# A hybrid decoder block on eight cores: projections and delta rule merged head by head

## The chip, the cores and the metric

The program runs on the 8 cores of one Trainium2 chip. All cores run the same instructions on different data: each owns 128 of the 1024 tokens and works on a window of the sequence that ends with its own tokens. Nothing is exchanged between cores. The time is the device time of the slowest core in microseconds (us); lower is better.

The engines of a core: PE (matmuls; PEld is its weight load, which overlaps), DVE (vector), ACT (scalar, activations), POOL (GpSimd) and SP, which here only issues DMAs. Each runs its own instructions in program order and waits on semaphores.

## What is computed

```
hn = modulate(rms_norm(h, norm_mix_gain[l]), sh_m, sc_m)     # 1024 channels, 1024 tokens
u, qkv, z, b, a = jnp.split(hn @ w_in[l], splits, axis=-1)   # 256 | 3*768 | 768 | 6 | 6
qkv = silu(causal_depthwise_conv(qkv, conv_w))               # width 4
q, k = l2_normalize(q) * 128 ** -0.5, l2_normalize(k)        # 6 heads of 128
# chunked delta rule per head; (eye + lower) is inverted per chunk, then in order of chunks:
def step(state, inp):
    v_new = u_c - w_c @ state
    o_c = (q_c * exp(g_c)) @ state + qk_c @ v_new
    state = state * exp(g_last) + (k_c * exp(g_last - g_c)).T @ v_new
y_gdn = rms_norm(o, o_gain) * silu(z);  y_pool = pool_mixer(u, ...)
h = h + gt_m * (concat(y_pool, y_gdn) @ w_out)
h = h + gt_f * ((silu(gate) * up) @ w_down)      # gate, up = hn2 @ w_gate_up, 2816 wide
return rms_norm(h, norm_final_gain)
```

The kernel uses chunks of 128 tokens, so a core's window has 8 chunks. Keys and values are needed for the whole window; queries, z and u only for the last 128 tokens and a short look-back. Columns of w_ada (16 MB) are summed on DVE into the modulation vectors.

## The kernel before

It has five stages, one after the other.

1. Start: x is normalised and modulated into `hn_hi` and `hn_lo` (a float32 split in two, for three-term products), and the k tiles of heads 0 and 1 are projected.
2. Projections: a list `STREAM` of weight tiles of 512 KB. SP loads `w_raw` into 3 buffers (it waits for `s_proj`, three tiles back), ACT makes `w_hi` (L768), POOL `w_lo` (L636), PE multiplies. A k or v tile ("kv", 12 of them) covers the window and is 48 matmuls of 512 columns (L1531); a q or u tile is 24 matmuls of 132 or 144 columns (L1566), a z tile 6 of 512 columns or as many columns in twelve (L1553). DVE runs the convolution of a k or v tile in 4 passes over 1024 columns (L1045, L1049), ACT its silu (L790) and, for keys, the square (L793), and PE sums the squares with 8 matmuls of one column (L1574, `key_norms`). DVE also takes 32 `ada_piece`s (L1111, L1115). All keys and values land in `kv`, 48 KB per partition.
3. Delta rule: it starts when the last projection and its silu are done. The 8 chunks are taken in pairs, all 6 heads at once. For a chunk: key products (L1668) times a decay matrix; the inverse of the triangular matrix by doubling, first inside 32x32 blocks and then over halves (`level_x`, ACT copies, `level_y`, DVE `level_t`; L1713), and meanwhile the recurrence of the two chunks before (`k_state`, DVE `rhs`, `v_new`, ACT copy, `state_delta`, DVE `state`). `keep_clock` issues matmuls without a use (L1459) where PE would wait.
4. Output: `own_sums` and the norms, y transposed, the output projection against `wo` (L1834), the gated residual and the second norm.
5. FFN: 22 tiles of w_gate_up and 11 of w_down, 1 MB each, in a ring of 6 and 3 buffers.

The order on each engine is written out by hand; the same loop nest stands in every engine's program. In before the nest of stage 3 is `for c0 in range(0, NCH, 2)` with `pair = (c0, c0 + 1)`.

## Time and profile before

| | |
|---|---|
| median of 3 runs | 653.17 us (651.27 to 654.75) |
| profiled execution | 648.69 us, span of its slowest core 647.1 us |
| spans of the eight cores | 632.3 to 647.1 us |
| mean granted clock of the cores | 0.913 to 0.928 |
| PE, DVE, ACT, POOL busy in the span | 540.3, 386.1, 212.4, 238.1 us |

### The profile page before, as it was taken

How to read it: one execution, taken by the hardware profiler on the slowest of the kernel's cores; microseconds unless marked ns; L12 is line 12 of the kernel's file. 1: busy time of each engine (PE TensorE's matmuls, PEld its weight loads, DVE VectorE, ACT ScalarE, POOL GpSimd, SP SyncE). 2: the span in 40 equal slices, each digit the busy share in tenths (PEclk: the TensorE clock that was granted, in tenths of full speed). 3: DMA queues.
4: the chain of work that ended last, by engine and by line, in shares of the span. 5: the costliest groups of instructions: out<-in, count | busy, mean ns of one | idle time of the engine just before them, and what ended most of it. 6: DMA issues, size and time to landing. Idle time of an engine off the chain costs nothing.

```text
span 647.1 us, 14960 instructions; the slowest of 8 cores (632.3 to 647.1 us)
## 1 busy us (share of the span) xinstructions
PE 540.3 (84%) x6055; PEld 419.4 (65%) x6055; DVE 386.1 (60%) x641; ACT 212.4 (33%) x304; POOL 238.1 (37%) x137
## 2 busy tenths in 40 slices
PE   0766887998999999498779989989878669999983
PEld 0344657887888788386548667676657237877772
DVE  0688737667755687576556537547424446975642
ACT  1533422232322123115140151141044016665750
POOL 7354243321223446158081070040006400736582
PEclk9999797796899899889997999999879788999998
DMA  8958323344434255813000000000245355599920
GB/s 237 332 167 235 94 66 110 118 131 130 133 129 128 100 198 192 237 31 104 4 4 3 4 4 4 4 2 5 76 188 196 138 218 202 204 351 329 370 105 32
DMA packets 18232, 85.98 MB, mean 133 GB/s; under 512 B 2100, under 2 KB 2804, under 8 KB 12916
## 3 DMA queue, kind: packets, MB, share of 16 engines
q1 hardware_dynamic: 17312, 83.70, 38.5%
q10 hardware_dynamic: 628, 1.25, 0.8%
q8 instruction: 49, 0.80, 0.5%
q0 software_dynamic: 224, 0.08, 0.2%
q14 instruction: 19, 0.16, 0.1%
HBM read 84.49 MB, written 0.52 MB: 131 GB/s over the span
## 4 chain that ended last, share of the span: by engine, by line
PE 55%; DVE 15%; issue 10%; ACT 7%; DMA 7%; POOL 4%; ACTq 0%; DVEq 0%; SPq 0%; POOLq 0%
PE ps L1531 15%; PE ps L1713 7%; PE ps L1668 7%; PE ps L1459 5%; PE ps L1875 4%; PE ps L1566 4%; DVE ps L1004 4%; DMA w_raw<-w_in 3%; DMA g_raw<-w_gu 2%; POOL d_lo L717 2%; PE ps L1574 2%; PE ps L1834 2%; PE ps L1895 2%; ACT Um L897 2%; PE ps L1674 2%
## 5 line engine op out<-in xcount | busy, mean ns | idle before, releaser
L636 POOL TENSOR_TENSOR w_lo<-w_raw,w_hi 128x1024 fp32r<-128x1024 f32 x26 | 66.5, 2559 | 124.1 <-ACT w_hi L768 123.9
L717 POOL TENSOR_TENSOR d_lo<-d_raw,d_hi 128x2048 fp32r<-128x2048 f32 x11 | 56.8, 5168 | 113.1 <-ACT d_hi L866 113.1
L1459 PE MATMUL ps<-ones,tri 128*128 128x512 bf16 x222 | 61.3, 398 | 15.8 <-ACT xsq L763 6.9
L768 ACT ACTIVATE w_hi<-w_raw 128x1024 fp32r<-128x1024 f32 x26 | 27.4, 1057 | 136.4 <-DMA w_raw<-w_in 136.4
L1409 DVE TENSOR_TENSOR g_lo<-g_raw,g_hi 128x2048 fp32r<-128x2048 f32 x20 | 57.6, 2906 | 19.3 <-ACT g_hi L861 19.3
L1531 PE MATMUL ps<-hn_hi,w_lo 128*128 128x512 f32 x160 | 55.0, 427 | 8.6 <-POOL w_lo L636 8.6
L1531 PE MATMUL ps<-hn_lo,w_hi 128*128 128x512 f32 x160 | 52.6, 412 | 0.0
L1531 PE MATMUL ps<-hn_hi,w_hi 128*128 128x512 f32 x160 | 51.5, 404 | 0.0
L1115 DVE SCALAR_TENSOR_TENSOR ada_acc<-ada_w,cols,ada_acc 128x1024 f32<-128x1024 f32 x28 | 45.0, 1607 | 8.4 <-DMA ada_w<-w_ada 5.9
L1049 DVE SCALAR_TENSOR_TENSOR acc<-ps,cols,acc 128x1023 f32<-128x1023 f32 (+2 forms) x36 | 46.1, 1281 | 4.1 <-DVE acc L1049 0.5
L885 ACT ACTIVATE Xq<-ps 128x192 f32<-128x192 f32 x40 | 13.2, 331 | 102.6 <-PE ps L1713 102.6
L861 ACT ACTIVATE g_hi<-g_raw 128x2048 fp32r<-128x2048 f32 x20 | 37.9, 1915 | 19.7 <-DMA g_raw<-w_gu 19.7
L1531 PEld LDWEIGHTS ps<-hn_hi,w_lo 128*128 128x128 f32 x160 | 31.9, 203 | 17.6 <-issue 11.4
L1459 PEld LDWEIGHTS ps<-ones,tri 128*128 128x128 bf16 x222 | 19.3, 101 | 35.5 <-issue 23.2
L1875 PE MATMUL ps<-g_lo,h2n_hi 128*128 128x512 f32 x88 | 35.7, 406 | 3.8 <-DVE h2n_lo L1403 2.6
L651 POOL TENSOR_TENSOR slg_hi<-tri,gl_hi 128x768 fp32r<-128x768 f32 x8 | 12.4, 1550 | 71.5 <-PE ps L1618 64.4
L1531 PEld LDWEIGHTS ps<-hn_lo,w_hi 128*128 128x128 f32 x160 | 32.3, 202 | 7.3
L1531 PEld LDWEIGHTS ps<-hn_hi,w_hi 128*128 128x128 f32 x160 | 31.9, 199 | 7.2
L1713 PEld LDWEIGHTS ps<-Tq,NA 32*32 32x32 f32 x1728 | 20.9, 106 | 22.1 <-issue 21.9
L1875 PE MATMUL ps<-g_hi,h2n_hi 128*128 128x512 f32 x88 | 35.3, 401 | 0.0
L1875 PE MATMUL ps<-g_hi,h2n_lo 128*128 128x512 f32 x88 | 35.2, 400 | 0.0
L1713 PE MATMUL ps<-Xq,Uq 32*32 32x32 f32 x1632 | 25.4, 194 | 11.5 <-issue 11.1
(255 smaller groups left out, 1169.7 us busy)
## 6 DMA issues: line engine op xcount, KB each, us to landing
g_raw<-w_gu SPq DMA_DIRECT2D x22, 1024.0 KB, 10.4
ada_w<-w_ada SPq DMA_DIRECT2D x32, 512.0 KB, 6.4
w_raw<-w_in SPq DMA_DIRECT2D x26, 512.0 KB, 4.7
d_raw<-w_down SPq DMA_DIRECT2D x11, 1024.0 KB, 7.3
ada_mw<-w_adam SPq DMA_DIRECT2D x8, 1024.0 KB, 11.4
hn_f<-x_t SPq DMA_DIRECT2D x8, 512.0 KB, 10.5
wo<-w_out SPq DMA_DIRECT2D x1, 4096.0 KB, 15.0
gate_m<-b_ada ACTq DMA_DIRECT2D x1, 512.0 KB, 5.5
```

The costliest lines, as they stand in the source:

```text
L636: g.tensor_tensor(w_lo[t % WS][:, :, :], w_raw[t % WS][:, :, :], w_hi[t % WS][:, :, :].bitcast(F32), ALU.subtract).then_inc(s_wlo, 1)
L717: g.tensor_tensor(d_lo[j % DS][:, :, :], d_raw[j % DS][:, :, :], d_hi[j % DS][:, :, :].bitcast(F32), ALU.subtract).then_inc(s_dlo, 1)
L768: a.activation(w_hi[t % WS][:, :, :], w_raw[t % WS][:, :, :], ACT.Copy).then_inc(s_whi, 1)
L861: a.activation(g_hi[h % GS][:, :, :], g_raw[h % GS][:, :, :], ACT.Copy).then_inc(s_ghi, 1)
L1049: last = v.scalar_tensor_tensor(out=dst[:, back:SEQ], in0=src[:, 0:SEQ - back], scalar=conv_col(j, HEADS + n), in1=dst[:, back:SEQ], op0=A ...
L1115: v.scalar_tensor_tensor(out=ada_acc[:, :], in0=ada_w[q % AW][:, :], scalar=ccol, in1=ada_acc[:, :], op0=ALU.mult, op1=ALU.add).then_inc(s ...
L1409: v.tensor_tensor(g_lo[h % GS][:, :, :], g_raw[h % GS][:, :, :], g_hi[h % GS][:, :, :].bitcast(F32), ALU.subtract).then_inc(s_glo, 1)
L1459: t_.matmul(ps[:, b, :], tri[:, :].bitcast(BF16)[:, 0:P], ones[:, :].bitcast(BF16).unsqueeze(1).to_broadcast([P, 2, 2 * P]), start=True, s ...
L1531: last = t_.matmul(ps[:, bank + b, :], w[t % WS][:, k, :], h[:, k, b * HALF:(b + 1) * HALF], start=(k == 0 and i == 0), stop=(k == KT - 1 ...
L1668: last = t_.matmul(ps[:, b, n * P:(n + 1) * P], lhs(h), rhs(h), start=True, stop=True)
L1713: return t_.matmul(ps[row:row + size, b, col:col + size], lhs, rhs, start=True, stop=True)
L1875: last = t_.matmul(ps[:, 2 + j % 3, :], h[:, k, :], w[g % GS][:, n, :], start=(k == 0 and i == 0), stop=(k == KT - 1 and i == 2))
```

## The change

Stages 2 and 3 become one. After the k tiles of heads 0 and 1, there are six periods, one per head. Period h projects the tiles in `PERIODS[h]`, cut into granules ("slots": three matmuls of 512 columns for a k or v tile, six of 132 for q). Behind a slot PE may run one step of the batch of head h (21 steps: decay matrix, key transposes, key products, the inverse for all 8 chunks at once, value transposes) and one of the recurrence of head h-1 (23 steps, three per chunk). `BATCH_AT` names the slot of each batch step; recurrence steps are spread evenly. Head 5's recurrence follows alone, with `keep_clock`, pool mixer, and the output projection of the first seven tiles of y between its steps; only the last tile is left behind it.

Other parts:
- The convolution's first tap moves from DVE to ACT (`current_tap`); three taps stay on DVE.
- `key_norms` on PE goes. ACT copies the transposed keys to `Kt` and squares them in PSUM with an accumulator, per chunk (`keys`); POOL takes the roots per head.
- `kdec` scales the ACT copy `v_new` (into `Wm`) instead of all keys on DVE; the POOL products with `rkt` go into the DVE operation that forms `NA`.
- One head's keys, values and inverse are held, not six. ACT alternates exp (decay) and silu (q, v, k) in each period.
- `wo` is loaded in two halves, the first before the last period ends. The FFN's first loads move: d0, g0 and g1 when the last values are transposed, g2 and then g3 and d1 when the last two heads' outputs are ready, g4, g5 and d2 after the output projection; before, d0 to g5 all stood ahead of it.

```diff
-STREAM = [("kv", 0), ("kv", 1)] + SMALL_AFTER[0] + SMALL_AFTER[1]
+GRANULES = {"q": 4, "u": 4, "k": 16, "v": 16, "z": 2}
+PERIODS = [[("q", 0), ("v", 0), ("k", 2), ("q", 1)], [("v", 1), ("k", 3), ("q", 2)],
+           [("v", 2), ("k", 4), ("q", 3)], [("v", 3), ("k", 5), ("q", 4)],
+           [("v", 4), ("q", 5)] + [("z", i) for i in range(HEADS)],
+           [("v", 5), ("u", 0), ("u", 1)]]
+SLOTS = [[(item, g) for item in items for g in range(GRANULES[item[0]])] for items in PERIODS]
...
+BATCH_STEPS, REC_STEPS = 21, 23
+BATCH_AT = [[0, 16, 17, 18, 19, 21, 22, 23, 24, 25, 26, 27, 28, 29, 30, 31, 33, 34, 36, 37, 39]]
+BATCH_AT += [[0, 1, 2, 4, 6, 8, 9, 11, 12, 14, 15, 17, 18, 20, 21, 23, 25, 27, 28, 30, 32]] * 3
...
+    return [r + 1 for r in range(REC_STEPS) if h and r * n // REC_STEPS == slot]
...
+ADA_AT = [[22, 26, 30, 38]] + [[3, 6, 9, 12, 23, 26, 29, 31]] * 3 + [[3, 6, 9, 12], []]
...
+            def current_tap(m):
...
+                a.activation(flat(dst[:, :, :]), bank2(b), ACT.Copy,
+                             scale=cols[:, col:col + 1]).then_inc(s_tap, 1)
...
+            def keys(h, hf):
+                act.wait_ge(s_ktr, 2 * h + hf + 1)
+                ch.link(a.activation(flat(Kt[h % 2][:, four(hf), :]), ps[:, k_bank(hf), :],
+                                     ACT.Copy))
+                for c in range(4 * hf, 4 * hf + 4):
+                    part = chunk(k_bank(hf), c)
+                    last = a.activation(part, part, ACT.Square,
+                                        accum_out=ssq[:, NCH * h + c:NCH * h + c + 1])
+                last.then_inc(s_kcp, 1)
...
-                keep_clock(b, {LEVELS - 2: 2, LEVELS - 1: 3}.get(lv, 2))
-                for h in range(HEADS):
+                for c in range(NCH):
...
-            for c0 in range(0, NCH, 2):
-                pair = (c0, c0 + 1)
...
+            def batch(h, s):
+                if s == 0:
+                    values(h - 1, 1)
+                elif s in (1, 4):
+                    decay_args(h, s // 4)
+                elif s in (2, 3):
+                    keys(h, s - 2)
+                elif s in (5, 6):
+                    key_products(h, s - 5)
+                elif s == 7:
+                    query_product(h)
+                elif s == 20:
+                    values(h, 0)
+                elif s % 2 == 0:
+                    level_x(h, (s - 6) // 2)
+                else:
+                    level_y(h, (s - 7) // 2)
...
+            for h in range(HEADS):
+                for slot, (item, g) in enumerate(SLOTS[h]):
+                    project(item, g)
...
+                    for r in rec_steps(h, slot):
+                        recurrence(h - 1, r)
+                    for s in batch_steps(h, slot):
+                        batch(h, s)
...
+            values(HEADS - 1, 1)
+            for r in range(1, REC_STEPS + 1):
+                recurrence(HEADS - 1, r)
...
+                if 17 <= r < 20:
+                    for b in range(2):
+                        out_project(r - 16, b)
```

How PE's rows stand at the middle of the inverse, before. `Tq`, `NA` are operands of `level_x`, `Xq`, `Uq` of `level_y`; `x24` is 24 blocks, six heads times four; `Um` and `Rm` are `v_new` of all six heads, `ones,tri` is `keep_clock`.

```order
L1459 MATMUL ps<-ones,tri 128x512 x7
L1713 MATMUL ps<-Tq_165,NA_163 32x32 x24
L1674 MATMUL ps<-ident,kv 128x128 x6
L1713 MATMUL ps<-Xq_168,Uq_166 32x32 x24
L1713 MATMUL ps<-Xq_169,Uq_167 32x32 x24
L1668 MATMUL ps<-Rm,Um_148 128x128 x6
```

The same place now, in period 1 (slots 14 to 16). `hn`, `w_lo`, `w_hi` are a slot of v tile 1; the single matmuls with `Um` and `Kt` are steps of head 0's recurrence.

```order
L1580 MATMUL ps<-hn_hi,w_lo_116 128x512
L1580 MATMUL ps<-hn_lo,w_hi_119 128x512
L1580 MATMUL ps<-hn_hi,w_hi_119 128x512
L1776 MATMUL ps<-Rm,Um_146 128x128
L1698 MATMUL ps<-Xq,Uq 32x32 x32
L1580 MATMUL ps<-hn_hi,w_lo_116 128x512
L1580 MATMUL ps<-hn_lo,w_hi_119 128x512
L1580 MATMUL ps<-hn_hi,w_hi_119 128x512
L1781 MATMUL ps<-Wm,Kt_144 128x128
L1698 MATMUL ps<-Tq,NA 32x32 x32
L1636 MATMUL ps<-ada_acc,ones 128x512
```

Between `level_y` and the next `level_x` there is now one slot of projection, and the matmuls without a use are gone.

DVE in the second half of period 1. `Tq`, `Uq` are the inverse, `va` the convolution of v tile 1, `Sm` and `Rm` the recurrence of head 0, `gate_m` a modulation row.

```order
L1159 TENSOR_TENSOR gate_m<-ps,gate_m 128x512
L1284 SCALAR_TENSOR_TENSOR Sm<-Sm,el,ps 128x128
L1216 COPY_PREDICATED Tq<-lmask,ps 128x256
L1239 STREAM_TRANSPOSE Uq<-Tq 128x256
L1079 SCALAR_TENSOR_TENSOR va<-ps,cols,va 128x1021
L1272 SCALAR_TENSOR_TENSOR Rm<-ps,neg,Vb_161 128x128
L1216 COPY_PREDICATED Tq<-lmask,ps 128x256
L1239 STREAM_TRANSPOSE Uq<-Tq 128x256
L1146 TENSOR_SCALAR ada_acc<-ada_w_106,cols 128x1024
L1284 SCALAR_TENSOR_TENSOR Sm<-Sm,el,ps 128x128
```

Before, the convolutions and ada pieces stood in stage 2 and these short steps in stage 3; now a short step that PE waits for can stand behind an operation over 1024 columns.

ACT at the start of period 1: `Wm` is the recurrence's copy, `NA` the exponential, `qT` the silu of q tile 1, `Kt` and `ssq` the keys.

```order
L872 ACTIVATE Wm<-ps,kdec 128x128
L781 ACTIVATE w_hi_120<-w_raw_114 128x1024
L836 ACTIVATE NA<-ps 128x512
L823 ACTIVATE qT<-acq_125 128x128
L825 ACTIVATE acq_125<-qT 128x128
L841 ACTIVATE Kt_145<-ps 128x512
L845 ACTIVATE ps,ssq<-ps 128x128 x4
L872 ACTIVATE Wm<-ps,kdec 128x128
L841 ACTIVATE Kt_145<-ps 128x512
```

The recurrence's copies now stand behind five operations on the keys.

Of the kernel before, what the change touches and what calls it, by code (L numbers as in the profile page):

```python
# [14 lines left out]
F32 = mybir.dt.float32  # L15
# [51 lines left out]
ADA_PIECES = [3, 3, 2] * 3 + [5, 3, 0]  # L67
# [30 lines left out]
def build_program():  # L98
# [126 lines left out]
    kv = at("kv", KV0, [NCH, NKV, P])  # L225
# [3 lines left out]
    acc = [at(f"acc{s}", ACC0 + 4 * KB * s, [NCH, P]) for s in range(2)]  # L229
# [10 lines left out]
    y = at("y", ADA + 4 * KB, [KT, P])  # L240
    qsq = at("qsq", ADA + 5 * KB, [HEADS, P])
    yT = at("yT", ADA + 8 * KB, [KT, P])
    xo = at("xo", ADA + 12 * KB, [D])

    def temps(name, n, off, free=(HEADS, P)):
        size = 4 * free[0] * free[1]
        return [at(f"{name}{s}", off + size * s, list(free)) for s in range(n)]

    HSZ = 4 * HEADS * P  # L250
    Kd, Vb, Um = (temps(n, 4, H0 + 16 * KB + 4 * HSZ * i) for i, n in enumerate(("Kd", "Vb", "Um")))
    Sm, Rm, QD, om = (at(n, H0 + 16 * KB + (12 + i) * HSZ, [HEADS, P])
                      for i, n in enumerate(("Sm", "Rm", "QD", "om")))
    rkt = [at("rkt0", ROWS + 12 * KB, [HEADS, P]), at("rkt1", ADA + 8 * KB, [HEADS, P])]
    slg_hi, slg_lo = (at(n, W0 + i * HSZ, [HEADS, P], F32R)
                      for i, n in enumerate(("slg_hi", "slg_lo")))
    Em, NA = (temps(n, 2, W0 + 2 * HSZ * (i + 1)) for i, n in enumerate(("Em", "NA")))
    Tq, Uq, Xq = (temps(n, 2, W0 + 6 * HSZ + HSZ // 2 * i, (HEADS, Q))
                  for i, n in enumerate(("Tq", "Uq", "Xq")))
    Th, Xh = (temps(n, 2, W0 + 6 * HSZ + 3 * HSZ // 2 + HSZ * i, (HEADS, 2 * Q))  # L260
              for i, n in enumerate(("Th", "Xh")))
    gdn_row = at("gdn_row", W0 + 10 * HSZ, [HD])
    psc_row = at("psc_row", W0 + 10 * HSZ + 512, [POOL_W])
# [19 lines left out]
    d_off = [H0, KV0, KV0 + 16 * KB]  # L283
# [12 lines left out]
    with ctx:  # L296
# [20 lines left out]

# [1658 lines left out]
```

## Rows read from the trace of the kernel before

**Rows 1.** Windows: the five stages of core 0, engines' busy time, clock, DMA

```profile
core 0: us, PE busy (x) PEld busy (x) DVE busy (x) ACT busy (x) POOL busy (x), PEclk, DMA share, GB/s
0.00:94.30 94.30, 58.07 (x241) 38.41 (x241) 56.69 (x103) 30.84 (x30) 44.64 (x50) 0.93 0.65 194
94.30:290.00 195.70, 179.76 (x858) 153.26 (x859) 130.45 (x158) 52.81 (x61) 69.33 (x29) 0.87 0.42 135
290.00:499.00 209.00, 181.85 (x4476) 138.73 (x4475) 113.63 (x307) 59.06 (x142) 63.15 (x44) 0.95 0.14 47
499.00:533.40 34.40, 22.95 (x65) 10.99 (x65) 15.38 (x27) 5.06 (x19) 8.21 (x4) 0.83 0.44 169
533.40:647.10 113.70, 97.71 (x418) 77.97 (x418) 69.97 (x49) 64.60 (x55) 52.79 (x11) 0.95 0.64 227
```

**Rows 2.** Chain that ended last, in order of time: start us, us, what

```profile
132.98 2.76 PE ps L1566 x24
226.98 10.90 PE ps L1531 x48
237.88 1.36 PE ps L1553 x6
250.29 1.69 PE ps L1602 x16
204.57 0.86 PE ps L1594 x2
354.82 0.81 PE ps L1674 x6
357.31 1.53 PE ps L1668 x12
512.34 11.95 PE ps L1834 x24
```

**Rows 3.** Timeline of stage 3: start us, us, engine, operation, records

```profile
362.03 1.21 PE L1713 MATMUL ps<-Xq,Uq 32*32 32x32 f32 x96
485.53 0.88 PE L1713 MATMUL ps<-Um,Xh 64*64 64x64 f32 x12 [0.21 <-ACT Xh L885]
486.34 1.60 PE L1668 MATMUL ps<-Sm,kv 128*128 128x128 f32 x12
487.38 1.67 DVE L1314 SCALAR_TENSOR_TENSOR Rm<-ps,neg,Vb 128x128 f32<-128x128 f32 x6 [0.32 <-PE ps L1668]
488.39 1.71 PE L1668 MATMUL ps<-Rm,Um 128*128 128x128 f32 x12 [0.45 <-DVE Rm L1314]
```

**Rows 4.** Groups by shape, stage 3: count, busy and mean ns, idle before

```profile
L1459 PE MATMUL ps<-ones,tri 128*128 128x512 bf16 x174 | 48.7, 392 | 7.7 <-ACT Um L897 3.5 <-DVE Um L1303 1.9 <-DVE Tq L1290 1.7
L1262 DVE COPY_PREDICATED Tq<-lmask,ps 128x192 f32<-128x192 int16 x32 | 11.3, 353 | 15.6 <-PE ps L1713 15.6
L1298 DVE STREAM_TRANSPOSE Uq<-Tq 128x192 f32<-128x192 f32 x32 | 12.1, 378 | 3.4
```

**Rows 5.** Groups by shape, stage 2

```profile
L1115 DVE SCALAR_TENSOR_TENSOR ada_acc<-ada_w,cols,ada_acc 128x1024 f32<-128x1024 f32 x28 | 45.0, 1607 | 8.4 <-DMA ada_w<-w_ada 5.9 <-DVE irk L1152 0.3 <-DVE beta L1193 0.2
L1049 DVE SCALAR_TENSOR_TENSOR acc<-ps,cols,acc 128x1023 f32<-128x1023 f32 x11 | 14.1, 1283 | 1.1
```

**Rows 6.** Timeline of ACT in stage 2, around a table load

```profile
141.64 1.28 ACT L827 ACT_TABLE_LOAD   x1
142.93 0.24 ACT L827 ACTIVATE sp<-sp 128x48 f32<-128x48 f32 x1
```

**Rows 7.** Windows of 5 us, columns as in rows 1

```profile
455.00:460.00 5.00, 2.97 (x124) 2.13 (x123) 1.80 (x5) 0.66 (x2) 0.00 (x0) 1.00 0.01 3
460.00:465.00 5.00, 4.90 (x102) 3.87 (x102) 2.48 (x8) 0.12 (x1) 0.00 (x0) 0.66 0.14 10
```

**Rows 8.** Timeline of ACT and DVE behind the recurrence

```profile
498.79 0.30 ACT L945 ACTIVATE Vb<-om 128x128 f32<-128x128 f32 x1
498.99 0.19 ACT L945 ACTIVATION_READ_ACCUMULATOR Vb<-om 128x1 f32 x1
504.61 5.98 DVE L1371 SCALAR_TENSOR_TENSOR y<-om,oc,zg 128x128 f32<-128x128 f32 x6
```

More of the change, by code:

```diff
@@ L238, in build_program @@
     cnt = at("cnt", ROWS + 11 * KB, [PT, P])
[L240 to L251, printed above, removed]
@@ new lines, in decay_exp @@
+            def decay_exp(h, hf):
+                act.wait_ge(s_arg, 2 * h + hf + 1)
+                a.activation(flat(NA[:, four(hf), :]), ps[:, other_bank(hf), :],
+                             ACT.Exp).then_inc(s_exp, 1)
+            def keys(h, hf):
[7 more added lines that the diff above has]
+                last.then_inc(s_kcp, 1)
@@ new lines, in keys, with key_products @@
+            def keys(h, hf):
+                if hf:
+                    pe.wait_ge(s_exp, 2 * h + 1)
+                else:
+                    pe.wait_ge(s_kvact, CONVS.index(("k", h)) + 1)
+                    if h:
+                        pe.wait_ge(s_vb, 2 * h)
+                for c in range(4 * hf, 4 * hf + 4):
+                    last = t_.transpose(chunk(k_bank(hf), c), kb[h % 3][:, c, :], ident[:, :])
+                last.then_inc(s_ktr, 1)
+            def key_products(h, hf):
+                if hf:
+                    pe.wait_ge(s_exp, 2 * h + 2)
+                else:
+                    pe.wait_ge(s_kcp, 2 * h + 2)
+                for c in range(4 * hf, 4 * hf + 4):
+                    last = t_.matmul(chunk(other_bank(hf), c), kb[h % 3][:, c, :],
+                                     kb[h % 3][:, c, :], start=True, stop=True)
+                last.then_inc(s_kk, 1)
@@ new lines, in _ @@
+            for h in range(HEADS):
+                for slot, (item, g) in enumerate(SLOTS[h]):
+                    project(item, g)
+                    if (h, slot) == (0, 1):
+                        pe.wait_ge(s_bat, 1)
+                        for cc in range(NCH):
+                            last = t_.matmul(ps[:, 6, cc * BA_ROWS:(cc + 1) * BA_ROWS],
+                                             ba_t[0:2 * BA_ROWS, cc * P:(cc + 1) * P],
+                                             ident_q[0:2 * BA_ROWS, :], start=True, stop=True)
+                        last.then_inc(s_batr, 1)
+                    for r in rec_steps(h, slot):
+                        recurrence(h - 1, r)
+                    for s in batch_steps(h, slot):
+                        batch(h, s)
+                    if slot == 9:
+                        q_norm(h)
+                    if (h, slot) == (0, 14):
+                        decay_sums()
+                    if h in (1, 2) and slot in (15, 19):
+                        gate_half(2 * (h - 1) + (slot - 15) // 4)
+                    if h in (3, 4) and slot == 15:
+                        ffn_columns(h - 3)
```

1396 lines of the change are left out of this document (670 added, 726 removed).

## The prediction

> **What bounds the kernel now.** I read the windows by stage first, then the chain, then the groups and single stretches. The windows [rows 1] cut the span in five. The start (94.3 us) and the FFN (113.7 us) run almost the same code afterwards; what changes lies between, from 94.3 us to the end of the output projection. That end is 512.34 + 11.95 = 524.3 us [rows 2], so 430.0 us are open to the change. In stage 2 PE is busy for 179.8 of 195.7 us, at a mean granted clock of 0.87; in stage 3 for 181.9 of 209.0 us, at 0.95. But 174 of the matmuls of stage 3 are `keep_clock` [rows 4], useless records of a mean 392 ns that overlap in pairs; the work without them is what counts. DVE is busy for 130.5 and 113.6 us of the same stages, so neither stage alone is near a DVE bound, and stage 3 is a chain between PE, ACT and DVE padded with fillers. The change can win there: projection matmuls replace the fillers.
>
> **The PE work of the merged stage**, at full clock, from the chain's pieces [rows 2]. Projections: ten k or v tiles of 10.90 us = 109.0; eight q and u tiles of 2.76 = 22.1; six z tiles of 1.36 = 8.2; together 139.3. One head's batch and recurrence: 296 blocks of 32x32 (4 levels of 2 x 32, then 16 and 24) at 1.21/48 us [rows 3] = 7.5; 16 blocks of 64x64 at 0.88/6 [rows 3] = 2.3; 33 float32 products of 128x128 (8 key, 1 query, 24 recurrence) at 1.53/6 [rows 2] = 8.4; 16 transposes at 0.81/6 [rows 2] = 2.2; the four decay matmuls and the query norm about 1.1 (four of 512 columns at 10.90/48, and one small). That is 21.5 us, six times 129. Head 5's recurrence and last transposes (24 x 0.255 + 4 x 0.135 = 6.7) fall behind the stage: 122. Four gate halves of 0.86, two column sums of 1.69 and about 2.4 for the ba transposes and decay sums: 9.2. Sum: 271 us. The six `key_norms` and the fillers are in the 430.0 and not in the 271, so nothing more is booked for them.
>
> **DVE beside it.** In a period of h = 1 to 3 PE has 24.5 us of projections, 21.5 of batch and recurrence and about 1.7 of gates: 47 to 48 us. DVE has six convolution passes of 1.28 us and two masks (8.1), eight ada pieces of 1.61 [rows 5] (12.9), four level steps on 256 columns (353 + 378 ns at 192 columns [rows 4], taken as 0.95 us: 3.8), 16 recurrence operations of 0.28 (1.67/6, pipelined) to 0.34 us (5), and 16 us that I sum from the nearest shapes: 8 decay products and 5 query-convolution operations at about 0.34 (4.4), first level (2.8), half copies (2.0), two value products (1.4), small scalars and gates (3), links between dependent operations (2.4). That is 46 us, as much as PE. Neither engine has spare time for the other's delays, and DVE works in order. ACT has about 27 us, summed in the same way (5.1 of it the keys, 5.2 table loads, 7 the weight and convolution copies): it has room, but not at the period's start.
>
> **Where it waits.** A step from PE over DVE and back takes 1.0 us for one head: 0.26 of product, 487.38 - 486.34 - 0.77 = 0.27 until DVE starts, 0.34 of DVE, 0.15 back [rows 3]. The table leaves 36/23 slots, some 2 us, between recurrence steps, and one slot plus perhaps a recurrence step (0.7 to 1.2 us) from `level_y` to `level_x`, which needs about 0.85. Both hold when DVE is free and break when a 1.28 to 1.61 us pass stands ahead. Places with a name: (a) Keys. `keys` puts a copy and four squares on ACT per half, 0.6 + 4 x (0.30 + 0.19) [rows 8] = 2.6 us, two halves in slots 2 to 4, with exponentials and silus beside them; ACT gets about 13 us of work in the first eight slots, PE about 10. 3 us. (b) From `key_products` at slots 8 and 9 to the first `level_x` at slot 12 DVE has 7 us of scalars, products and first level, PE 4.5 us of slots. 3 us. (c) The rest of the period, 3 us for a pass ahead of a short step now and then. So 9 us for each of three periods. Period 0 waits for the softplus chain (ACT exp, ln, exp with table loads, DVE between) at `decay_sums` in slot 14: 8 us, and 4 more at its first levels. Period 4 has four slots fewer and six z tiles, each needing a DMA, an ACT and a POOL pass in three buffers: 11. Period 5 has 24 slots for 21 batch steps: 8. Together 58 us, a fifth over the 271. Below, the bound is nothing (every wait filled); above, it is rival 2.
>
> **Table loads.** In period 1 to 5 ACT goes exp, silu, exp, silu: four loads. The row shows 1.28 us, and the next activation starts 0.01 us behind it [rows 6], so a period pays 5.2 us, included in ACT's 27. The Trainium skill, "ScalarE: Activation LUTs", section "What ACT_TABLE_LOAD costs", speaks against the change: each switch costs the 1283 ns and a drain of about 1380 ns, 2.66 us. By that rule the time would be that of rival 4.
>
> **The end.** Behind the last slot DVE has both pool windows and a value product ahead of head 5's second step: about 7 us. Steps 3 to 15: 13 us, plus 2 for DVE's norms. The five y operations that stand in the middle cost 5.98/6 = 1.0 us each before, beside POOL's tiles [rows 8], 0.34 alone: 4. The transposes of y 1. Steps 16 to 22 each carry two output matmuls of 1.00 us or less (11.95/12 [rows 2], partly at the lower clock; 0.86 at full) and 0.26: 14. Last step 1. Sum 42 to 43. Then one head's norm, one y operation, one transpose, two matmuls: 9 us, where 499 to 524.3 stood for all heads. With 1.2 us ahead of the first slot: 1.2 + 271 + 43 + 9 = 324 against 430.0: 106 us less before any wait. The FFN I leave at its length: three of its first nine tiles load later, but 9 us lie between the output projection and its first matmul, as now (524.3 to 533.4), which take 3 MB. If that cover is gone, it is 3 us.
>
> **The sum.** 106 - 58 = 48 us. The profiled execution took 648.7 us (span 647.1 and 1.6 around it), so 600.7; the median of the runs lies 4.5 higher: **605 us**.
>
> **Rivals.** (1) The waits are mostly hidden, at most 25 us in all: 547 to 572 us. For it: where DVE is free, the table gives each step its latency. Against: DVE has 46 us of 48. (2) The waits stand, and the clock falls too, for the fillers are gone. Where PE was busy for 2.97 of 5 us the clock of the next 5 us was 0.66 [rows 7], that is partly the lower level. If the merged stage gets stage 2's mean, 0.87 [rows 1], 26% of its time is at half speed; that is 0.13/0.87 = 15% of the work, taking twice as long: 0.15 x 271 = 40 us, for 645. Against: projections are dense, and stage 2 lost much of its clock around `key_norms` and single long stalls. The Trainium skill, "TensorE: Matmul & The Clock Gate", section "A second HAM failure mode: psum-queue depth-cycling", says that many short idle times between groups of matmuls make the clock swing between its levels. The pair of windows agrees for one place. (3) Slower: one mechanism, in-order DVE. Some 115 merged recurrence steps and 125 batch steps each wait for DVE or ACT behind a long operation. The 106 us of room are used up at a mean wait of 0.44 us per step; I assume 0.24. If each step met half a 1.6 us pass on average (0.8 us), the time would be 653 - 106 + 192 = 739; at 0.5, 667. For it: DVE's load. Against: only 14 of a period's DVE operations are that long. (4) Table switches cost twice their row, for 15 of the 20 in periods 1 to 5 nothing hides it: 15 x 1.3 = 20 us, for 625; the next activation 0.01 us behind the load [rows 6] speaks against it. (5) Nothing changes: the gain in the fillers is given back exactly; a narrow case between (2) and (3), no mechanism of its own.
>
> **Chances.** Forecast, waits of 30 to 80 us: 0.43, its own range 577 to 627. Rival 1: 0.20. Rival 2: 0.21, 627 to 650. Rival 3: 0.08. Rival 4: 0.05. Rival 5: 0.03. The range 562 to 642 leaves out the better part of rival 1 and the worse of 2, with 3 and 5: 2 in 10. Half a per cent, 3.3 us, is about what a measurement of this kernel can tell from no change: faster 0.89, same 0.03, slower 0.08.
>
> **What the profile will show.** PE's projection groups run from 95 us to about 425 us with the blocks between them, and PE's useful busy time there is near 271 us at full clock. DVE is busy for about 85 to 90% of periods 1 to 3. PE's waits name ACT at the keys (a), DVE's `NA` and first level (b), and the decay sums in period 0. The recurrence of head 5 takes 40 us and the FFN its 108. I am wrong if the periods take under 50 us (waits filled) or over 62, if the clock in them is under 0.93, or if the FFN waits longer for its tiles.

## The result, and the profile after

The changed kernel takes 704.24 us (median of 4 runs, 702.73 to 707.04) against 653.96 us for the kernel before on the same chip: a ratio of 1.0775, 95% interval 1.0712 to 1.0838. 605 us had been forecast, in a range of 562 to 642. So the sign was wrong, and the miss is 99 us.

The windows of core 7 of the changed kernel, to set beside [rows 1]: the start, periods 0 to 5, the tail up to the last output matmul, the stretch up to the FFN, and the FFN. The columns are those of [rows 1].

```profile
core 7: us, PE busy (x) PEld busy (x) DVE busy (x) ACT busy (x) POOL busy (x), PEclk, DMA share, GB/s
0.00:94.30 94.30, 56.59 (x241) 37.33 (x241) 55.33 (x102) 34.18 (x34) 46.70 (x53) 0.95 0.61 194
94.30:162.00 67.70, 55.27 (x826) 43.72 (x827) 34.39 (x67) 22.68 (x52) 17.46 (x12) 0.85 0.15 49
162.00:227.80 65.80, 54.75 (x840) 43.98 (x838) 40.94 (x75) 25.07 (x53) 13.17 (x9) 0.90 0.30 91
227.80:292.70 64.90, 53.45 (x839) 42.61 (x837) 41.38 (x75) 24.79 (x53) 14.19 (x9) 0.92 0.29 91
292.70:357.80 65.10, 53.40 (x850) 43.52 (x850) 40.43 (x74) 24.81 (x53) 14.18 (x9) 0.92 0.29 90
357.80:435.60 77.80, 60.67 (x850) 50.61 (x850) 34.56 (x70) 29.38 (x58) 25.73 (x14) 0.78 0.22 71
435.60:497.10 61.50, 51.66 (x804) 44.20 (x805) 24.61 (x59) 22.20 (x51) 10.01 (x7) 0.75 0.11 40
497.10:563.90 66.80, 46.66 (x161) 25.10 (x161) 30.69 (x54) 8.02 (x26) 19.54 (x8) 0.78 0.37 136
563.90:572.50 8.60, 4.19 (x18) 1.86 (x16) 5.66 (x14) 2.39 (x5) 0.55 (x1) 0.89 0.88 333
572.50:686.00 113.50, 102.92 (x418) 84.17 (x418) 66.00 (x49) 63.24 (x55) 50.82 (x11) 0.85 0.68 234
```

Periods 1 to 3 take 65 us each where 57 had been reckoned, periods 4 and 5 78 and 62, and the tail 67. The granted clock is 0.92 at best and 0.75 in period 5. (Some executions of every one of these programs are some per cent longer, with a lower clock on one die: the ratios here leave them out and the times in us don't, and this profile is of such an execution, with 0.85 in the FFN where the later profiles have 0.95.)

From the records I worked out, for every core, what the merged stage (from the first slot of period 0 to the end of period 5) is made of. A stretch of one granted clock counts its PE time without fillers, times that clock, as work at full clock; the rest of that time is the price of the lower clock; then the time in fillers alone, then the idle time. The numbers are medians over the 8 cores, taken period by period and added, in us (they need not add up exactly). "Tail" is head 5's recurrence up to the last output matmul, "to FFN" what lies between that and the FFN's first matmul.

```
merged stage            length  work at   lower  fillers  idle | tail  to FFN
                              full clock  clock
forecast                  330      271       0       0      58 |   52     9
the changed kernel        405      277      54       0      73 |   67     9
e1 fillers                400      287      28      51      34 |   67     9
e2 short ada              402      277      55       0      69 |   67     9
e3 later products         412      277      62       0      74 |   67     9
e4 no squares             397      276      55       0      66 |   67     9
e5 early norms            377      287      50       0      39 |   67     9
e6 pool behind y          409      276      59       0      73 |   49    16
e7 both                   377      288      50       0      39 |   49    16
e8 both, fillers          378      296      36      28      19 |   49    16
e9 tail order             379      287      54       0      40 |   50     9
e10 ada later             381      287      48       0      44 |   50     9
e11 two loads             402      276      55       0      70 |   67     9
e12 fillers 1 to 3        372      289      43      10      30 |   48     9
e13 split taps            371      289      42       9      31 |   47    10
```

e6 leaves the merged stage as it is and still has 409 where the changed kernel's own profile has 405; the 4 us lie in period 0 (77 against 72). A difference of that size between two rows isn't told from chance, and the ratios decide.

The PE work was forecast to 6 us. The lower clock (54), 15 us more of waits and 15 more of tail are most of the rest.

The same sum for both kernels, from the first slot to the last output matmul (medians over the cores as they are), shows what the merge bought. Before: 420 us, of them 309 work at full clock, 31 for the lower clock, 38 fillers, 44 idle. After: 476 us, of them 302 work, 65, 14 and 94. So 24 us of fillers went, the work fell by 7, and 50 us of idle time and 34 of lower clock came in their place.

What PE waits for in the merged stage, over all six periods of core 7 (engine, line waited for, us in total, times, longest):

```profile
PE ps L1683 <- DVE NA L1204: 23.8, 6, 5.9
PE ps L1781 <- ACT Wm L872: 16.6, 8, 3.2
PE ps L1763 <- DVE Sm L1284: 7.0, 4, 2.4
PE ps L1593 <- POOL w_lo L668: 4.7, 2, 4.3
PE ps L1698 <- ACT Xq L855: 3.9, 5, 2.7
PE ps L1625 <- DVE gl_lo L1323: 3.1, 1, 3.1
```

The largest is one wait a period (4.0 us in each of periods 1 to 3): the query product (L1683) waits for the key products. Behind it stands a chain. Pieces of the chain of waits at the start of period 2, in order of time (start us, us, what):

```profile
233.97 1.28 ACT L836
...
235.92 1.28 ACT L823
...
240.82 0.96 ACT ps L845 x6
...
242.48 1.68 POOL rnorm L677
...
244.26 2.25 DVE nfk L1180
...
246.61 0.91 DVE nfk L1182
...
247.62 0.89 DVE kdec L1183
```

From the first exponential's table load to the query product's release (251.7) some 18 us pass on ACT, then POOL, then DVE, while PE has about 13 us of slots. The three products of 128 x 8 numbers on DVE (`nfk`, `nfk`, `kdec`) end with one POOL pass after the other (a third, like the second, follows):

```profile
244.12 2.36 POOL L668 TENSOR_TENSOR w_lo<-w_raw,w_hi 128x1024 fp32r<-128x1024 f32 x1
246.43 1.05 POOL L684 TENSOR_TENSOR slg_hi<-tri,gl_hi 128x512 fp32r<-128x512 f32 x1
```

Together they take 4.0 us in each of periods 1 to 3, on every core. In e5 below, where no POOL pass runs beside them, the three take 0.5. What the wait does to the clock, in windows of the same place:

```profile
240.00:246.00 6.00, 5.58 (x36) 4.97 (x37) 3.54 (x4) 4.82 (x13) 3.92 (x3) 1.00 0.46 159
246.00:252.00 6.00, 2.02 (x10) 1.44 (x10) 5.19 (x15) 0.00 (x0) 2.49 (x3) 0.98 0.00 0
252.00:258.00 6.00, 3.95 (x72) 2.87 (x72) 5.10 (x11) 0.27 (x1) 0.00 (x0) 0.50 0.22 66
258.00:264.00 6.00, 5.93 (x142) 4.73 (x142) 1.37 (x4) 0.64 (x3) 0.00 (x0) 0.67 0.39 120
264.00:270.00 6.00, 6.00 (x147) 4.59 (x147) 3.41 (x7) 2.50 (x5) 0.00 (x0) 1.00 0.27 87
```

PE idles for 4 of 6 us; behind that the clock is 0.50 and 0.67, and from 264 us it is full again with PE busy throughout.

In the tail, the timeline shows DVE and POOL side by side (start us, us, engine, operation):

```profile
516.41 4.50 POOL L730 TENSOR_TENSOR d_lo<-d_raw,d_hi 128x2048 fp32r<-128x2048 f32 x1 [2.18 <-ACT d_hi L948]
...
518.64 2.30 DVE L1381 TENSOR_TENSOR oc<-oc,rnorm 128x5 f32<-128x5 f32 x1
...
520.86 1.89 POOL L738 CAST g_hi<-g_raw 128x2048 fp32r<-128x2048 f32 x1
521.04 7.15 DVE L1383 SCALAR_TENSOR_TENSOR y<-qT,oc,zg 128x128 f32<-128x128 f32 x5
522.89 4.62 POOL L739 TENSOR_TENSOR g_lo<-g_raw,g_hi 128x2048 fp32r<-128x2048 f32 x1
528.11 0.34 DVE L1272 SCALAR_TENSOR_TENSOR Rm<-ps,neg,Vb 128x128 f32<-128x128 f32 x1
...
528.59 0.76 PE L1776 MATMUL ps<-Rm,Um 128*128 128x128 f32 x2 [8.62 <-DVE Rm L1272]
```

A product of 128 x 5 numbers ends with POOL's pass at 520.9, and the five y operations only after POOL's next one (522.89 + 4.62 = 527.5). Head 5's recurrence step stands behind them, and PE waits 8.62 us. The last y operation alone takes 4.67 us, beside the second gate tile:

```profile
554.35 4.67 DVE L1383 SCALAR_TENSOR_TENSOR y<-qT,oc,zg 128x128 f32<-128x128 f32 x1
554.37 4.49 POOL L739 TENSOR_TENSOR g_lo<-g_raw,g_hi 128x2048 fp32r<-128x2048 f32 x1
```

### The profile page after: what moved, and what is told of

It is laid out like the page before. It is cut to its first block, busy times and chain, and to the rows that moved or that the text cites. A ratio compares the mean times of both kernels' runs of the same rounds, so it can differ in the third digit from the quotient of the medians.

```text
span 701.2 us, 14705 instructions; the slowest of 8 cores (686.1 to 701.2 us)
## 1 busy us (share of the span) xinstructions
PE 553.7 (79%) x5834; PEld 428.4 (61%) x5834; DVE 372.3 (53%) x635; ACT 256.7 (37%) x437; POOL 209.8 (30%) x133
## 4 chain that ended last, share of the span: by engine, by line
PE 52%; DVE 22%; ACT 10%; issue 9%; POOL 4%; DMA 1%; DVEq 1%; ACTq 1%; POOLq 0%
PE ps L1881 10%; PE ps L1580 9%; PE ps L1698 8%; PE ps L1901 4%; DVE ps L1041 3%; PE ps L1815 3%; PE ps L1502 2%; PE ps L1609 2%; DVE kb L1079 2%; ACT ps L845 2%; DVE NA L1204 2%; PE ps L1776 2%; DVE Uq L1216 2%; PE ps L1593 1%; DVE y L1383 1%
## 5 line engine op out<-in xcount | busy, mean ns | idle before, releaser
L1580 PE MATMUL ps<-hn_hi,w_lo 128*128 128x512 f32 x160 | 83.5, 522 | 2.0 <-POOL w_lo L668 2.0
L1580 PE MATMUL ps<-hn_hi,w_hi 128*128 128x512 f32 x160 | 69.9, 437 | 0.0
L1580 PE MATMUL ps<-hn_lo,w_hi 128*128 128x512 f32 x160 | 69.6, 435 | 0.0
L872 ACT ACTIVATE Wm<-ps,kdec 128x128 f32<-128x128 f32 x42 | 15.3, 364 | 100.0 <-PE ps L1776 100.0
L855 ACT ACTIVATE Xq<-ps 128x256 f32<-128x256 f32 x30 | 11.5, 383 | 102.8 <-PE ps L1698 102.7
L1502 PE MATMUL ps<-ones,tri 128*128 128x512 bf16 x117 | 34.8, 443 | 8.1 <-ACT xsq L776 6.9
L1284 DVE SCALAR_TENSOR_TENSOR Sm<-Sm,el,ps 128x128 f32<-128x128 f32 x36 | 12.4, 344 | 52.0 <-PE ps L1781 51.2
L1272 DVE SCALAR_TENSOR_TENSOR Rm<-ps,neg,Vb 128x128 f32<-128x128 f32 x42 | 14.6, 348 | 36.5 <-PE ps L1763 28.9
L1781 PEld LDWEIGHTS ps<-Wm,Kt 128*128 128x128 f32 x84 | 17.5, 221 | 23.7 <-issue 20.9
L1781 PE MATMUL ps<-Wm,Kt 128*128 128x128 f32 x84 | 19.5, 319 | 14.7 <-ACT Wm L872 14.7
## 6 DMA issues: line engine op xcount, KB each, us to landing
g_raw<-w_gu SPq DMA_DIRECT2D x22, 1024.0 KB, 10.6
wo_b<-w_out SPq DMA_DIRECT2D x1, 2048.0 KB, 10.4
```

What stands on the lines that cost most here:

```text
L1502: t_.matmul(ps[:, b, :], tri[:, :].bitcast(BF16)[:, 0:P], ones[:, :].bitcast(BF16).unsqueeze(1).to_broadcast([P, 2, 2 * P]), start=True, s ...
L1580: last = t_.matmul(ps[:, bank + b, :], w[t % WS][:, k, :], h[:, k, b * HALF:(b + 1) * HALF], start=(k == 0 and n == 0), stop=(k == KT - 1 ...
L1781: t_.matmul(ps[:, 5, 2 * P:3 * P], Kt[h % 2][:, c, :] if c < LAST else QD[h % 2][:, :], Wm[:, :], start=True, stop=True).then_inc(s_sd if ...
```

## The experiments

Each was timed against the kernel before on one chip, but not all on the same chip; a ratio stands with its 95% interval, and the changed kernel has 1.0775. One per cent is 6.5 us. What an experiment gained is read from the ratios.

**e1_fillers.** In `project`'s loop on PE. Each `fill` also waits first until the convolution or activation that last read its bank pair is done, which can hold PE up by itself:

```
+ if item[0] == "z" and g == 0: fill(h, slot, 6)
+ fill(h, slot, 2 if h > 3 else 3 if slot < 14 else 0)   # ahead of recurrence()
+ if s == 7: fill(h, slot, 18)                           # ahead of query_product
+ fill(h, slot, 14)                                      # ahead of decay_sums
```

> The changed kernel with useless matmuls (keep_clock) put back where PE waits in the merged stage: 18 ahead of the query product, 14 ahead of the decay sums, 3 ahead of each early recurrence step of periods 1 to 3, 2 ahead of each step in periods 4 and 5, 6 ahead of a z tile. Theory C (clock): in the profile after, PE is busy for 328 us of the merged stage's 401 where 271 were reckoned at full clock, so 57 us are the lower clock; fillers that lie in the waits win most of it back: 704 becomes about 665. Theory W (waits): the clock is a by-product and the waits on ACT and DVE (73 us) set the pace; fillers leave 695 to 710. If fillers lengthen the path, over 710.

694.64 us, 1.0622 (1.0566 to 1.0677): 10 us less; the merged stage of the profile is 5 shorter. The price of the lower clock halves, from 54 to 28 us. On core 7, period 3 keeps a clock of 1.00 and still takes 64.5 us:

```profile
290.10:354.60 64.50, 58.07 (x887) 44.58 (x886) 40.55 (x74) 24.90 (x53) 14.17 (x9) 1.00 0.30 91
```

Fillers and idle together are 85 us where idle alone had been 73, so part of them lay on the path, and what counts as work is 10 us more, for a reason that no run shows. Periods 1 to 3 together pay 5 us for the lower clock instead of 14 and are 4 us shorter. Theory C's 40 us fall: holding the clock with these fillers gave back little.

**e2_short_ada.** `ada_piece`: columns `0:16` for `0:1024` from the second piece on.

> The changed kernel with 31 of the 32 ada pieces on DVE cut to 16 of their 1024 columns (their loads stay; the modulation rows are left incomplete). Theory D (DVE in order, the prediction's rival 3): short steps stand behind these 1.28 to 2.07 us passes, some 38 us of DVE time in the merged stage; without them the waits shrink by 20 us or more and the clock with them: under 680. Theory S (a serial chain at each period's start: convolution, silu, exponentials, keys, root, scalars, products) has only one or two of these passes on it: 695 to 704.

693.73 us, 1.0629 (1.0574 to 1.0683). That is 9.5 us less, just below theory S's range and far from theory D's. The merged stage is 402 us, 3.5 under the changed kernel's profile and 7 under e6's, and the idle time falls from 73 to 69 where theory D wanted 20 us. So theory D isn't the main cause, though it isn't nothing either: 31 of DVE's long passes shrunk, and PE's waits hardly did. This kernel leaves the modulation rows incomplete.

**e3_later_products.** The table of periods 1 to 3 (4 likewise):

```
- [0, 1, 2, 4, 6, 8, 9, 11, 12, 14, 15, 17, 18, 20, ...]
+ [0, 1, 2, 3, 4, 10, 11, 13, 14, 16, 17, 19, 20, 22, ...]
```

> The changed kernel with other slots for the batch steps of periods 1 to 4: the second decay step in slot 4 and the key products in slots 10 and 11 (8 and 9 in period 4), the levels behind them closer together. Theory S: PE's wait ahead of the query product (17.8 us in these four periods, 4.0 to 4.8 each) is filled with projections, and with it the lower clock behind it (some 5 us of work a period): 704 becomes 670 to 680. Theory D: the waits only move, 700 to 708.

705.26 us, 1.0788 (1.0735 to 1.0842): nothing, where theory S forecast 24 to 34 us and theory D that the waits only move. They did move. The wait named fell from 23.8 to 17.5 us, and two others took its place:

```profile
PE ps L1683 <- DVE NA L1204: 17.5, 6, 5.9
PE ps L1781 <- ACT Wm L872: 11.1, 5, 3.2
PE ps L1655 <- ACT ps L845: 10.0, 5, 2.6
PE ps L1776 <- DVE Rm L1272: 7.9, 6, 2.7
```

The second decay step, now in slot 4 instead of 6, waits for ACT's key squares (L845). The edit moved both ends, one later and one earlier, so it doesn't tell what later key products alone would do; in this table PE only meets the same chain at another place.

**e4_no_squares.** ACT's `keys`: one copy of a constant into the four sums in place of four squares.

> The changed kernel with ACT's eight key squares of each head (0.3 us and a 0.19 us read of the sum each) replaced by two small copies of a constant; the key norms are left out. It takes 3.5 us a period from ACT between the key transposes and POOL's root. Theory S: the chain is shorter by that in every period and the half clock behind it too: 675 to 685. Theory D: ACT is off the path, 700 to 704.

691.38 us, 1.0581 (1.0518 to 1.0643): 13 us less, where 19 to 29 had been expected. That expectation took 0.30 and 0.19 us for a square and its read, 3.5 us a period; in the trace the two overlap and the next square starts 0.28 us after the last:

```profile
239.06 0.27 ACT L845 ACTIVATE ps<-ps 128x128 f32<-128x128 f32 x1
239.26 0.18 ACT L845 ACTIVATION_READ_ACCUMULATOR ps<-ps 128x1 f32 x1
239.34 0.26 ACT L845 ACTIVATE ps<-ps 128x128 f32<-128x128 f32 x1
```

All squares together keep ACT busy for 14.5 us in the changed kernel, and the copies in their place for 2.5. So 12 us left ACT and the kernel became 13 shorter: the squares seem to lie on the path with all of their time. This kernel leaves the key norms out.

**e11_two_loads.** ACT: `if h and slot == 7: q_act(h)` in place of slot 1.

> The changed kernel with one edit: the silu and square of q in slot 7 instead of 1, behind both exponentials, so that ACT loads its table twice a period instead of four times. If the loads at the period's start are on the path (1.28 us each, two of them ahead of the key copies): 2.6 us in each of five periods, with the waits' share of the clock 10 to 15 us less than 704. If each cost the double of its row (the prediction's rival 4), 25. If they lie beside other work, 702 to 705.

694.6 us, 1.0656 (1.0617 to 1.0695): 8 us less, where 10 to 15 had been expected for loads on the path and 25 for loads of double price. The doubled price of rival 4 isn't seen.

**e5_early_norms.** The norms of head h+1 are made late in period h:

```
+ ACT  key_squares(n): NA <- Square(kb[n % 3]), one pass, behind the last level_x
+ PE   key_sums(n): 8 x matmul(ps[:, 6, c:c+1], NA[:, c, :], ones[:, 0:1])
+ DVE  ssq <- ps[:, 6, 0:8] + EPS;   POOL root;   DVE key_scalars(n)
- ACT  4 squares in keys(h, hf);  - POOL, DVE: root and scalars in the period's start
  ACT  q_act(h) and the later key tile's silu from slots 1 and 35 to slot 6
```

> The changed kernel with the key norms taken off the period's start: one square of the next head's 1024 key columns on ACT late in the period before, eight one-column sums on PE, POOL's root and DVE's scalars there too, the silu of q and of the later key tile moved behind both exponentials (two table loads a period instead of four). Theory S: some 10 us of serial work leaves the chain in each of five periods; PE's 73 us of idle time in the merged stage fall to about 40 and the lower clock's 54 with them to 40: 704 becomes 655 to 670. Rival R (the two runs before, each only 10 us faster): what is taken off one place is waited for at the next; 690 to 698.

670.57 us, 1.0304 (1.0225 to 1.0383): 31 us less. PE's idle time falls from 73 to 39 us; the lower clock still costs 50. The gain is more than those of e4 and e11 together (21), for POOL's root and DVE's scalars left too, and with them the meeting with POOL's passes: over the six periods DVE's three products take 3 us instead of 20.

```profile
291.25 0.17 DVE L1191 SCALAR_TENSOR_TENSOR nfk<-rnorm 128x8 f32<-128x8 f32 x1
```

How much of the 31 us comes from that alone stays open: no run kept the norms in their place and ordered only POOL's passes behind the products. Theory S holds for the waits, but not for its claim that the clock would follow them far.

**e6_pool_behind_y.** POOL's tail:

```
- d_lo_sub(0)
+ pool.wait_ge(s_y6, 1)
  for h in range(G_POOL): ...       # gate tiles 0 and 1
+     pool.wait_ge(s_y6, 2)         # behind tile 0
+ d_lo_sub(0)
```

> The changed kernel with POOL's first FFN tiles ordered behind DVE's y operations in the tail (a wait of POOL for them; the first down tile behind the first gate tiles). Theory P (DVE's operations on two SBUF tiles stand still while POOL's long passes run: five y took 7.15 us, the last one 4.67, the products ahead of them 2.30 and 1.75): the tail is 12 to 14 us shorter, 704 becomes 690 to 692. Rival: the tiles come as much later for the FFN, 700 to 704.

688.27 us, 1.0571 (1.0489 to 1.0654): 13 us less. The five y operations (core 7):

```profile
532.47 1.40 DVE L1385 SCALAR_TENSOR_TENSOR y<-qT,oc,zg 128x128 f32<-128x128 f32 x5
```

The products ahead of them and the last y take 0.15, 0.16 and 0.35 us. That is 2.1 us where 15.9 stood. The tail is 18 us shorter, and 7 of them come back ahead of the FFN, for POOL's pass now meets another operation on two SBUF tiles (the same place in e7_both, core 2):

```profile
522.36 0.35 DVE L1404 SCALAR_TENSOR_TENSOR y<-qT,oc,zg 128x128 f32<-128x128 f32 x1
526.04 0.69 DVE L1445 TENSOR_TENSOR junk<-ps,gate_m 128x512 f32<-128x512 f32 x1 [3.32 <-PE ps L1849]
526.83 3.17 DVE L1446 TENSOR_TENSOR xo<-junk,xo 128x512 f32<-128x512 f32 x1
529.92 0.68 DVE L1445 TENSOR_TENSOR junk<-ps,gate_m 128x512 f32<-128x512 f32 x1
530.70 4.20 DVE L1446 TENSOR_TENSOR xo<-junk,xo 128x512 f32<-128x512 f32 x1
```

Here the last y operation is back at 0.35 us. `junk` reads one of its inputs from PSUM and keeps its 0.69 us; `xo` reads both from SBUF and is stretched.

**e7_both.** Both edits.

> The edits of e5_early_norms and e6_pool_behind_y together. If both theories hold, the gains add: 642 to 658. If R holds, 678 to 686.

657.41 us, 1.0118 (1.0025 to 1.0211): the gains add up (31 + 13 expected, 43 measured).

**e8_both_fillers.**

> e7_both with fewer fillers than in e1_fillers (8 ahead of the query product, 14 ahead of the decay sums, 2 ahead of early recurrence steps, 1 ahead of each in periods 4 and 5, 6 ahead of a z tile). Theory C (lower clock that is on the path): 10 to 15 us less than e7_both. Theory W: the same within 3 us.

659.98 us, 1.0135 (1.006 to 1.0211), no gain over e7, where theory C wanted 10 to 15: the lower clock costs 14 us less, fillers and idle together 8 us more, and the work 8 more. Periods 1 to 3 are 1 to 2 us shorter each, period 0 is 5 longer.

**e9_tail_order.** POOL: both gate tiles and `d_lo_sub(0)` behind the first y operations, in its idle time; `pool_windows(0)` in slot 21 of period 5; `keep_clock(6, 6)` at step 14 and `keep_clock(6, 1)` behind it.

> e7_both with the tail ordered once more: in e7 the two additions into xo took 3.17 and 4.20 us beside POOL's second gate tile, against some 0.69 us alone, so both gate tiles and the down tile now go on POOL right behind the first five y operations, in POOL's idle time; the first pool windows move into period 5 (3.5 us off the tail's start); one or a few fillers stand ahead of the late recurrence steps. Theory P: 6 us less between output projection and FFN, 3.5 less ahead of step 3, 2 to 3 from the clock: 657 becomes 644 to 647, below the kernel before. Rival: POOL's passes now meet other operations of DVE, 655.

653.49 us, 1.0047 (1.0016 to 1.0078): some 5 us less than e7, where 10 to 13 had been forecast. From the output projection to the FFN it is 9.2 us again instead of 15.6, as expected; the tail itself is no shorter (50.0 for 49.2), so the windows' move and the added fillers gave nothing between them. (e12 keeps the move without those fillers and has a tail of 48.)

**e10_ada_later.**

```
- ADA_AT [3, 6, 9, 12, 23, 26, 29, 31]    gate halves in slots 15, 19
+ ADA_AT [12, 14, 16, 19, 26, 28, 30, 31] gate halves in slots 20, 24
```

> e9_tail_order with the ada pieces of periods 1 to 3 moved from slots 3, 6, 9, 12 to 12, 14, 16, 19 and the gate halves behind them. Theory D (now that the key norms are gone, the long DVE passes, 1.3 to 3.3 us each, are what the short steps at the period's start wait behind): 3 us in each of three periods, 8 to 10 us less than e9_tail_order. Theory S: nothing, since leaving the pieces out in e2_short_ada gave 3.5 us in the whole merged stage: within 3 us.

656.39 us, 1.0092 (1.0061 to 1.0123), not faster than e9, where theory D wanted 8 to 10 us. PE's idle time rose from 40 to 44 us. With e2, two runs now speak against theory D as the main cause.

**e12_fillers_1_to_3.** `keep_clock` in periods 1 to 3 alone.

> e9_tail_order without its added tail fillers, and with fillers in periods 1 to 3 alone (8 ahead of the query product, 2 ahead of each recurrence step of slots 4 to 13). In e8_both_fillers these three periods were 0.9 to 2.2 us shorter each, and periods 0 and 4 were longer. Theory C: 4 to 6 us less than e9_tail_order, 648, at or just under the kernel before. Theory W: 652 to 654.

645.97 us, a ratio of 0.9947 (0.9908 to 0.9986), 6 to 7 us less than e9 and theory C's number. The three periods take 59.4 us each instead of 61.6 in e9, with the lower clock's price there down from 19 to 7 us. So where a wait has a known place, a few fillers in it do pay, some 2 us a period.

**e13_split_taps.** DVE: `kv_conv(m, 3)` of a key tile in slot 5 of the next period. ACT's silu of that tile moves from slot 6 to 8 with it, and the fillers stand from slot 7 on.

> e12_fillers_1_to_3 with the third convolution pass of each later key tile moved from the end of its period to slot 5 of the next, so that head h-1's first state copy on DVE (PE waits 2.9 us for the step behind it) stands behind one long pass less. Theory D: 1 to 2 us in each of four periods, 4 to 8 us less than e12. Theory S: the pass is met again by the steps of slots 5 and 6, within 2 us of e12.

650.3 us, 0.9953 (0.9906 to 1.0): no difference from e12 that these intervals can tell, and not theory D's 4 to 8 us.

**e14_before_pool_wait.** The kernel before, one line in POOL's loop over the gate tiles, behind the root:

```
  g.tensor_tensor(oc[:, 2, :], oc[:, 1, :], mhalf[:, 0:HEADS], ALU.pow)
+ pool.wait_ge(s_y6, 1)
```

> The kernel before with one line: POOL waits for DVE's y operations ahead of its second gate tile. Theory P: the product ahead of y (1.76 us) and the six y (5.98 us) fall to about 0.2 and 1.7 to 2, as in e6, so the time is 5 to 6 us less than the kernel before, a ratio of 0.991. Rival: the second gate tile's 6.4 us then hold up the additions into xo or the FFN's first matmuls, ratio 0.998 to 1.003.

639.74 us, 0.9878 (0.9831 to 0.9925): the fastest of all, and faster than both kernels. The product (1.76 us before) and the six y operations (5.98 us in [rows 8]), and the first addition into xo:

```profile
497.93 0.17 DVE L1370 TENSOR_TENSOR oc<-oc,rnorm 128x6 f32<-128x6 f32 x1 [1.57 <-POOL oc L730]
498.20 1.66 DVE L1372 SCALAR_TENSOR_TENSOR y<-om,oc,zg 128x128 f32<-128x128 f32 x6
507.55 0.69 DVE L1383 TENSOR_TENSOR xo<-junk,xo 128x512 f32<-128x512 f32 x1
```

The gate tile still ends at 506.6 us, ahead of that addition. The gain expected was 5 to 6 us; 8 (5 to 11 by the interval) were measured. DVE's operations are 5.9 us shorter, and the clock gives some more: the stretch from DVE's `om` to the first gated sum, on core 0, in the kernel before and then in e14:

```profile
497.60:519.20 21.60, 14.58 (x43) 7.08 (x42) 9.71 (x15) 3.11 (x15) 8.78 (x4) 0.84 0.38 143
492.80:506.80 14.00, 12.57 (x43) 5.99 (x42) 3.85 (x16) 3.00 (x15) 8.90 (x4) 1.00 0.45 171
```

On all eight cores this stretch is 7 to 9 us shorter, at a mean clock of 1.00 where it had been 0.76 to 0.84. Set against e14, and not against the kernel before, the best merged kernel (e12, with POOL's wait in it as well) isn't ahead: 0.9947 against 0.9878, with intervals that just overlap.

## Why the prediction was wrong

**The PE work** of the merged stage, 271 us at full clock, was right: 277.

**The clock** was the step that failed most. The sum booked the merged stage at full clock, and the text would be wrong "if the clock in them is under 0.93": it is 0.75 to 0.92, which costs 54 us. Up to the last output matmul the kernel before, with its fillers, paid 31 us for the lower clock and the changed one 65, where the sum had booked nothing in the stage. Rival 2 had the mechanism and its size (40 us), with a chance of 0.21, but it too ended at 645. The argument against it, "projections are dense", holds only for the later part of periods 1 to 3, where core 7's clock is full. Periods 0, 4 and 5 pay 10.6, 15.2 and 13.8 us of the 54. Rival 2 cited the Trainium skill, "TensorE: Matmul & The Clock Gate", section "A second HAM failure mode: psum-queue depth-cycling": short idle times between groups of matmuls make the clock swing. The list of granted clocks of core 7 agrees: in periods 4 and 5 stretches at 1.00 and 0.50, mostly of 3.4 to 13.7 us each, take turns.

But the price isn't what its removal gives. e1 won back 26 us of it and the kernel became 10 us shorter; e8 14 us, and nothing. That fits slower PE time lying beside chains on ACT and DVE that PE would have waited for, but the fillers and their own waits cost time as well, and the runs don't part the two. How much of the last 43 to 54 us could be won stays open: no run held the clock without paying for it in fillers.

**The waits** were put at 58 us and were 73. Period by period they were put at 12, 9, 9, 9, 11 and 8 us and were 14.0, 11.4, 10.4, 10.5, 17.2 and 9.8; the decay sums of period 0, put at 8, took 3.1. Most of their places were named rightly: (a) the keys on ACT, (b) the key products on DVE, and POOL's pass for a z tile in period 4. Their shape wasn't: (a) and (b) were priced as two gaps of 3 us, each the difference of two loads. They are one chain: ACT's silu and exponentials with their table loads, squares, POOL's root, DVE's scalars and products, some 18 us long, with POOL passes that hold DVE's three small products up for 3.5 us. PE idles for some 10.5 us in each of periods 1 to 3: 4.0 at the end of this chain, and most of the rest for the recurrence's copies on ACT and DVE (`Wm` 3.7 and `Sm` 2.1 to 2.4 in periods 2 and 3). e5 shows that the chain is the cause of much of it: the norms moved out, 34 us of idle time gone. One price in it was too high, not too low: [rows 8] has the read of a square's sum start 0.10 us before the square ends, so the two aren't to be added. A half's four squares were put at 1.96 us and take 1.2.

**In-order DVE** (rival 3, the slower side, 0.08). DVE was put at 85 to 90% in periods 1 to 3, and is busy for 41 of 65 us, 63%. e2 took nearly all of its long passes out and gained 9.5 us, with 4 us less of PE's idle time; e10 and e13 moved some of them and gained nothing. The sign came from the rival's side; its mechanism accounts for some 10 us at most.

**Table loads** (rival 4): e11 took out two of four a period, ten in all, and the time fell by 8 us: 0.8 us for each load, under the row's 1.28, as if not every load was on the path. In the trace of the changed kernel the load at 235.92 starts 0.05 us behind the activation ahead of it (235.27 + 0.60) and ends 0.02 us before the next (237.22), so the drain that the prediction cited beside the load isn't seen here.

**The tail** was put at 43 + 9 us and took 67. The y operations were priced at 1.0 us each by the mean of [rows 8]. That mean hid what the row was: six operations, of which one or two stood still until POOL's pass ended. The five together took 7.15 us with 2.30 ahead of them, the last one 4.67 with 1.75, and each time PE waited behind them. e6 took these four numbers away, 13.8 us, and the tail became 18 us shorter. The Trainium skill has this in "SBUF — State Buffer", section "Who interferes with whom": a VectorE (DVE) instruction with two SBUF inputs contends with a GpSimd (POOL) instruction that reads SBUF, for a pair of ports that works as an exclusive lock. The traces agree: `xo` takes 4.20 us beside POOL in e7 and 0.69 without in e14, and `junk`, with one input in PSUM, 0.69 both times.

**The FFN** kept its length, as forecast: 9 us ahead of it, and 113 us in all later profiles.

In sum, against the forecast's 599 us of span: work 6, lower clock 54, waits 15, tail 15, FFN 2 and start 1.5, together 94 of the 96.5 us by which the median core (695.6 us) is longer. The rest is that medians were added: the merged stage as a whole has a median of 408 us.

## What to carry to other kernels

When two stages are merged so that one fills the other's waits, follow the longest serial chain at each period's start through every engine and compare it with the PE slots that stand beside it; a balance of engine loads doesn't show it. The fillers that a merge makes superfluous as work may have been what held the clock: price the merged stage at a lower clock too. An operation on a few numbers that takes microseconds in a timeline was a blocked one here: look at what POOL runs beside it, and order POOL's long pass behind it, as in e14. And before two stages are merged, mend such a place in the kernel that stands: here that alone brought more than the merge.

## What the runs showed of the hardware

Filling PE's waits brought the clock of period 3 on core 7 from 0.92 to 1.00 and changed its length by 0.6 us (65.1 to 64.5); over periods 1 to 3, the price of the lower clock fell by 9 us and the periods by 4. So what the lower clock costs in a stage needn't be on its path. A DVE operation of 0.15 to 0.35 us with both inputs in SBUF took up to 4.67 us beside POOL's passes over 128x2048 tiles; the kernel before pays for the same thing, 5.98 us against 1.66 for its six y operations. Where that waiting went, PE's granted clock stayed at 1.00 on all cores, from a mean of 0.76 to 0.84.
